# Turning and mixing ahead of the scores within a visit, in two softmax attentions

## What was changed

The order of TensorE's three steps within a visit is changed in both attentions. Which job a step handles, the buffers and the waits ahead of every step stay, and so do the programs of VectorE, ScalarE and GpSimd.

```diff
@@ nsa_attention, visit j
         def _(pe):
-            if j < n:
-                scores(j, pe)
             if 2 <= j < n + 2:
                 turn(j - 2, pe)
             if 3 <= j < n + 3:
                 mix(j - 3, pe)
+            if j < n:
+                scores(j, pe)
```

## The computation

```python
s = einsum('bghqd,bgkd->bghqk', qb, keys) * scale - slopes * dist    # scores
p = masked_softmax(s, ok)                                            # exp(s - max) / sum
o = einsum('bghqk,bgkd->bghqd', p, values)                           # mixing
...
out = gb[..., 0:1] * o_c + gb[..., 1:2] * o_s + gb[..., 2:3] * o_w   # sparse: three gated sums
```

## Where the time went without the edit

| | |
|---|---|
| time, median of 3 runs | 1809.7 us (1807.55 to 1810.04) |
| profiled execution | 1814.15 us, its span 1812.1 us |
| TensorE matmuls busy | 1768.2 us, 98% of the span |
| VectorE / ScalarE / GpSimd busy | 815.5 / 639.2 / 545.0 us |
| sparse attention, 590 to 770 us: TensorE busy | 178.29 of 180 us |
| dilated attention, 1020 to 1110 us: TensorE busy | 88.85 of 90 us |

### Its profile

One profiled execution on the slowest core, in us unless ns is written; L12 is line 12 of the kernel. 1 busy time (PEld: TensorE's weight loads), 2 busy tenths in 40 slices (PEclk: granted clock), 3 DMA queues, 4 the chain that ended last, 5 costly groups with the idle time before them and its releaser, 6 DMA issues. The chain is left out here.

```text
span 1812.1 us, 27796 instructions
## 1 busy us (share of the span) xinstructions
PE 1768.2 (98%) x11247; PEld 1310.3 (72%) x11247; DVE 815.5 (45%) x1588; ACT 639.2 (35%) x1317; POOL 545.0 (30%) x415
## 2 busy tenths in 40 slices
PE   7999999999999999999999999999999999999998
PEld 5899988888897777778988877987963443533533
DVE  5676566344312544364362465324334524344333
ACT  5642244333224544444362365454421110100110
POOL 3342144536544543282453233353200000000000
PEclk9999999999999999999999999999999999999999
DMA  5220113213233210162322232222559999999997
GB/s 165 93 75 26 48 57 98 90 47 105 76 99 95 71 59 24 53 234 82 114 93 91 67 111 60 93 94 100 203 196 391 423 420 424 424 424 424 423 424 296
DMA packets 134548, 312.28 MB, mean 172 GB/s; under 512 B 15744, under 2 KB 102416, under 8 KB 111632
## 3 DMA queue, kind: packets, MB, share of 16 engines
q1 hardware_dynamic: 134416, 310.45, 45.6%
HBM read 308.33 MB, written 2.10 MB: 171 GB/s over the span
## 5 line engine op out<-in xcount | busy, mean ns | idle before, releaser
L322 POOL TENSOR_TENSOR unit_low<-unit_ring,unit_high 128x512 fp32r<-128x512 f32 x332 | 440.7, 1351 | 643.5 <-ACT unit_high L315 643.2
L361 PE MATMUL dense<-hT,unit_high 128*128 128x512 f32 x496 | 196.1, 395 | 2.0 <-DVE hT L2597 1.4
L315 ACT CAST unit_high<-unit_ring 128x512 fp32r<-128x512 f32 x332 | 187.1, 621 | 27.2 <-PE dense L363 18.0
L363 PE MATMUL dense<-hT,unit_low 128*128 128x512 f32 x496 | 193.5, 390 | 0.0
L362 PE MATMUL dense<-hT,unit_high 128*128 128x512 f32 x496 | 193.2, 389 | 0.0
L481 PE MATMUL dense<-unit_high,hT 128*128 128x256 f32 x496 | 142.8, 288 | 1.6 <-POOL unit_low L322 1.3
L482 PE MATMUL dense<-unit_low,hT 128*128 128x256 f32 x496 | 140.3, 283 | 0.0
L483 PE MATMUL dense<-unit_high,hT 128*128 128x256 f32 x496 | 140.3, 283 | 0.0
L4853 DVE TENSOR_TENSOR x<-x,side 128x512 f32<-128x512 f32 x128 | 81.6, 683 | 100.4 <-PE side L4678 99.0
L4641 PE MATMUL gate_sums<-expert_slot,xT 128*64 128x512 f32 x512 | 116.9, 597 | 0.0
L4641 PE MATMUL up_sums<-expert_slot,xT 128*64 128x512 f32 x512 | 116.2, 596 | 0.0
(11 more groups left out here) (694 smaller groups left out, 3676.4 us busy)
## 6 DMA issues: line engine op xcount, KB each, us to landing
expert_slot<-w_exp_gate SPq DMA_DIRECT2D x60, 1024.0 KB, 15.7
expert_slot<-w_exp_down SPq DMA_DIRECT2D x60, 1024.0 KB, 16.4
expert_slot<-w_exp_up SPq DMA_DIRECT2D x58, 1024.0 KB, 17.0
unit_ring<-w_in SPq DMA_DIRECT2D x55, 1024.0 KB, 5.1
unit_ring<-w_mkv SPq DMA_DIRECT2D x8, 1024.0 KB, 5.5
unit_ring<-w_br SPq DMA_DIRECT2D x14, 512.0 KB, 6.2
expert_slot<-w_exp_up SPq DMA_DIRECT2D x12, 512.0 KB, 5.0
x<-x SPq DMA_DIRECT2D x8, 512.0 KB, 5.8
```

The source lines that it names most:

```text
L315: nc.scalar.copy(high[:, at:at + 512], raw[:, at:at + 512]).then_inc(*self.rounded.up())
L322: nc.gpsimd.tensor_tensor(low[:, at:at + 512], raw[:, at:at + 512], high[:, at:at + 512], ALU.subtract).then_inc(*self.split.up())
L361: nc.tensor.matmul(out, high[:, k, c], rh, start=(k == 0), stop=False)
L363: last = nc.tensor.matmul(out, low[:, k, c], rh, start=False, stop=(k == kd - 1))
```

## Measured

The edit cost 0.92% of the run time.

With turning and mixing ahead of the scores the kernel takes 1826.9 us (median of 4 runs, 1826.2 to 1828.1); the kernel before took 1808.9 us in the runs beside them. The ratio is 1.0092 (95% interval 1.0081 to 1.0104): 18 us slower.

The account below looks back on a forecast made before the run. The prediction took TensorE to bound both attentions and summed 5 + 2 + 9 + 2 - 2 = 16 us of loss to 1825 us, 8 times in 10 between 1812 and 1838 us; chance of slower 0.80.

Parts of the forecast that it names:

- the change moves no work but shortens the pipeline: Both attentions: the next turning is covered only by the woven piece between visits, before by a whole visit; 16 us slower.
- four waits of 1.2 us for the scaling: Sparse attention, step 1: a 4.2 us chain from scores to scaling against a 3.0 us woven piece; 5 us in all.
- steps 3 and 5: Sparse attention: as short a woven piece, chain estimated at 3.3 us; eight waits of 0.3 us, 2 us.
- the four visits with no projection behind them: Dilated attention, visits 7, 11, 13, 15: turning waits for keeping, uncovered or behind four transposes; 2.7 + 3 x 2.1 = 9 us.
- The other visits: Dilated attention, visits with a woven piece of near 2.8 us: lose perhaps 2 us together.
- The old waits: TensorE's waits in the old order, 1.7 us before sparse turning and 0.6 us before dilated scores, go; wins about 2 us.
- little is given back behind the attentions: Stages behind the attentions: TensorE fills these too, so little of the loss is given back; no size given.
- the 18 us forecast for them: New waits in both attentions: 5 + 2 us in the sparse one, 9 + 2 us in the dilated one.
- strongest way to the other side: Both attentions: chains to scaling and keeping start earlier, woven pieces cover them, only the old waits go; ends at 1807 us.

## Review

### Why the prediction was right, and which terms were off

The main cause of the 18 us is that TensorE now waits for a chain that starts at the scores it has just made: in the changed kernel turning (the transposes of the scaled rows) waits 10.0 us for ScalarE's keeping (its copy of older turned rows into SBUF) in the dilated attention and 6.6 us for VectorE's scaling of the rows in the sparse one, where turning and scores together had waited 2.9 us. With ScalarE and VectorE made to keep and scale before they treat the new scores, and TensorE's new order unchanged, the kernel took 1812.1 us beside 1811.6 us for the kernel before (ratio 1.0000, 0.9988 to 1.0013).

Point by point, the prediction being 1825 us:

- **That the change moves no work but shortens the pipeline** held: TensorE is busy for 1769.2 us after and 1768.2 before, and each attention loses its own part. With the dilated attention alone changed the kernel took 1.0064 times the time before, with the sparse one alone 1.0026, and with both 1.0092.
- **Sparse attention, four waits of 1.2 us for the scaling, one for each pair of heads after its step 1, 5 us in all**: three waits of 1.34 us and a first one of 2.55, 6.6 us. The chain was read from a visit in the middle; the first job's is longer. In the kernel before that first turning had waited too, 1.7 us.
- **Its steps 3 and 5, which also have one woven piece behind them, eight waits of 0.3 us, 2 us**: none. The chain was estimated at 3.3 us. In one visit of each step in the changed kernel's trace the scaling ended 2.3 and 2.7 us after the scores, the keeping of both halves 3.0 and 3.1 us after them, and the first half of the turning needs only the first half of that keeping; the piece of 3.0 us covered it.
- **Dilated attention, the four visits with no projection behind them, 2.7 + 3 x 2.1 = 9 us**: 2.91 + 2.24 + 2.33 + 2.33 = 9.8 us. **The other visits, 2 us**: 0.2 us. There the woven piece covers the chain almost exactly.
- **The old waits, 2 us, vanish**: this missed in the main. The 0.6 us ahead of the dilated scores went, but the 1.7 us ahead of the first sparse turning did not; that wait grew to 2.55 us.
- **The term that was missing is the clock.** The sum counted waits only. After one wait in the sparse attention and three in the dilated one the granted clock fell to 0.50, the lower of its two levels, and each fall withheld 1.7 us by windows of 2 us, 6.8 us in the profiled execution. Against the same steps without a fall each cost some 1.5 us, 6.1 us together: 1.6, 1.5 and 1.5 us in the dilated attention, and 1.5 us in the sparse one, where the first turning and what follows it up to the next took 8.77 us, and 7.23 us in the kernel with the sparse attention alone changed, whose clock stayed at 1.00 there. A turning after such a wait took 1.94 us in place of 1.06. The Trainium skill, page "TensorE: Matmul & The Clock Gate", section "Part 1: The HAM clock gate", states that a gate sets the engine's clock by how busy the engine has been recently, and its table of states has a busy one at 2.4 GHz and an idle one at 1.2 GHz; the trace agrees, with 1.00 before these waits and 0.50 after them.
- **That little is given back behind the attentions** held: from the end of the dilated attention to the first expert product 217.1 us before and 217.2 after.

So the path was right, and that the total came so near was in part luck: 16.6 us of waits, near the 18 us forecast for them, less 2.9 of old ones, is 13.7, and the clock that the sum left out makes up the rest, and more: 13.7 + 6.1 = 19.8 us against 17.0 us by the two stages. The other 2.8 us come back in the visits themselves. Where nothing waits, the same three steps are shorter in the new order: from the start of the last product ahead of them to the first one behind them a visit of the sparse attention took 3.00 us before (693.61 to 696.61) and 2.85 us after (696.02 to 698.87), one of the dilated attention 3.31 us before (1080.76 to 1084.07) and 3.21 us after (1086.24 to 1089.45). Added up over the visits this is, as an estimate, some 2 us in the sparse attention and 1 us in the dilated one. With the scaling and the keeping put ahead on VectorE and ScalarE the sparse attention took 180.5 us, against 182.2 before, although its first turning still waited 2.3 us, and 1.7 before; the same kernel lost about as much again in the dilated one, to a wait of 2.8 us for another branch and a lower clock behind it. Why the steps are shorter in this order was not tested.

The prediction's strongest way to the other side, chains that start early enough for the woven pieces to cover them, did happen in most visits; it failed in the eight where the piece is short for its chain or missing, and for the old wait ahead of the first sparse turning.

### What to carry to other kernels

In a software pipeline the slack of a step is counted along each engine's program, from the step that starts the chain to the step that waits for its end. Moving a step to the other end of a visit changes no dependence in the source, but can take almost a whole visit out of that slack; before such a move, ask which older results the other engines hand over only after they have treated the step that was moved. If the order of one engine has to be turned round, turn the others with it: hand over the old results first, then treat the new ones.

### What was not expected of the hardware

After waits of 2.3 to 2.9 us on TensorE, between stretches in which it was busy, its granted clock fell to 0.50 in the changed kernel, and each time this cost some 1.5 us on top of the wait. It doesn't always fall: in the changed kernel the clock fell after the waits at 1072, 1110 and 1124 us, and stayed at 1.00 after that of 2.24 us at 1098. With the sparse attention alone changed, a first wait of 2.56 us in the same place brought no fall, where in the changed kernel 2.55 us did. From this turning to the next TensorE took 7.23 us without the fall and 8.77 us with it, for the same instructions. Timeline of TensorE and windows of that kernel:

```profile
597.31 0.88 PE L2251 MATMUL core<-ident,probs 128*128 128x128 f32 x6 [2.56 <-DVE probs L2238]
...
604.54 1.03 PE L2251 MATMUL core<-ident,probs 128*128 128x128 f32 x8
```

```profile
598.00:600.00 2.00, 2.00 (x11) 1.16 (x10) 0.92 (x3) 0.32 (x1) 0.00 (x0) 1.00 0.00 0
600.00:602.00 2.00, 2.00 (x10) 1.68 (x9) 1.77 (x8) 2.00 (x9) 0.00 (x0) 1.00 0.02 4
```

And of the changed kernel:

```profile
598.01 0.92 PE L2251 MATMUL core<-ident,probs 128*128 128x128 f32 x6 [2.55 <-DVE probs L2238]
...
606.78 1.03 PE L2251 MATMUL core<-ident,probs 128*128 128x128 f32 x8
```

```profile
598.00:600.00 2.00, 1.99 (x10) 1.14 (x10) 0.00 (x0) 0.00 (x0) 0.00 (x0) 0.68 0.01 3
600.00:602.00 2.00, 2.00 (x6) 1.28 (x5) 1.38 (x7) 0.85 (x3) 0.00 (x0) 0.50 0.00 0
```

The granted clock is the last figure but two. Why one such wait brings the fall and another of the same length does not, these runs don't tell. The falls also differ from one execution of a kernel to the next: of the 24 runs of the kernel before, the one with the lowest mean granted clock (0.993) took 1817.3 us, and the one with the highest (0.999) 1807.6 us.
